# A fused diffusion-trunk layer on eight cores: the opening rebuilt (bf16 modulation with standing weights, other staging places, casts in the order of their data)

## The chip, the cores and the metric

The kernel runs on the eight cores of one Trainium2 chip. Each core works on its own inputs and nothing is exchanged between them. The metric is device time in microseconds (us) of the slowest core. A profiled execution is described by its span, which is the time from the first to the last instruction on one core.

## The reference

Every core computes one layer for one latent sequence (2048 tokens) and two prompt sequences (256 tokens each), 1024 features wide. Cut to what matters here:

```python
mod = silu(cond) @ w_ada + b_ada                   # cond: 1024, w_ada: 1024 x 3072
shift, scale, gate = split(mod, 3)
h = rmsnorm(x, norm_g) * (1 + scale) + shift
u, v, g_a, c_q, c_kv, k_rope, g_b = split(h @ w_in)   # 512,512,512,256,128,64,512
a_out = gelu(u) * (w_s mixed over 128-token chunks of rmsnorm(gelu(v), g_v) + b_s) * silu(g_a)
q = rmsnorm(c_q) @ w_uq;  ckv = rmsnorm(c_kv)      # low-rank attention, 4 heads
attn = softmax(q . keys(ckv, k_rope, cached context)) . values
y = rmsnorm(x + gate * (concat(a_out, attn * silu(g_b)) @ w_o), final_g)
```

Outputs are `y` for prompts and latents and the prompts' new `ckv` and `k_rope`. Two condition vectors are used on each core: column 0 for the latents, column 1 for the prompts.

## The kernel before, in words

**Two phases.** Phase A projects the tokens in five groups of 512 tokens. Group 0 holds the two prompts, groups 1 to 4 the latents. Phase B is the latents' attention in 160 units and the output projection. Every engine has a program of its own and walks through the same hand-written list of steps, `PLAN_A` (line 55, built with `group_plan` from line 30) and then `PLAN_B`. An engine does its part of a step and skips steps in which it has none. Engines meet only through semaphores: `F_full` counts the results that PE has completed in six PSUM banks used in turn, `F_done` their release, `T_full` and the `T_done` pair do the same for two banks of transposes, and `d_...` counts a transfer's landing.

**The steps of a group** are, in the order of the plan: `v` (four token tiles, GELU by ACT, then on POOL a square and a product with `g_v`, on DVE a sum), `u` (four, GELU by ACT), `ck` (four, the low-rank part, squares by ACT), `ckr` (the norms of `ck`), `vr` (the norms of `v`), `ga` (SiLU by ACT, product with `u` on POOL), `ctr` (transposes of the normalised low-rank parts; ACT copies `cqnT`), `gb`, `qr`, `q` and `mix`. `xst` is the statistics and the scaling of the next group's input tiles: ACT squares two tiles (line 704) and computes the inverse root, DVE scales them (line 890). It comes in two halves. `trk` is the transposing of the scaled tiles by PE (line 437) and their modulation into `hT`, even ones by DVE (line 920) and odd ones by ACT (line 723).

**The opening** is what stands ahead of group 0, and group 0 itself:

- SP's queue loads, in order: the conditions, `x` tiles 0 and 1, three pieces of `w_ada`, then tiles 2 and 3 (each waits until DVE has scaled an earlier tile) among the other five pieces, small vectors, and the five parts of `w_in` in the order v, u, ck, ga, gb. All weights come as f32 into places that the kernel needs only later (`ada_st`, `win_st`, from line 259). Behind gb follow `g_v_bc` (line 1301), `kvg_bc`, and the inputs of group 1.
- `mod` (line 412): PE multiplies in f32, the condition (128 x 2) is the standing operand and each 128 x 2048 piece of `w_ada` streams past it in four matmuls of 512 columns. The result has two rows and 2048 columns. `modT` (line 425) turns it by 16 f32 matmuls of two columns, after ACT and DVE have copied it out of PSUM. DVE then makes scale and shift (`g1T`, `shT`).
- POOL's queue loads and casts to bf16 on the way: the key and query factors (`w_uqnT`, `w_ukT`), the cached context (`ckv_tok`, `krt`), `w_sT`, `b_s`, `w_v`, and the rotary tables `csk` and `csq`, all issued in the first 9 us.
- `wprep` multiplies the two factors (line 445), `cache` transposes the cached context (lines 454 and 456). Both stand ahead of group 0.
- `cast` turns a part of `w_in` into bf16: its first half by DVE (line 881), its second by ACT (line 692). PE waits for both halves before the part's first use in group 0 (`need_w`).

```python
PLAN_A = [("mod",), ("xst", 0, 0), ("xst", 0, 1), ("modT",)] + [("trk", 0, q) for q in range(4)]
PLAN_A += [("wprep",), ("cache",)]
```

## Time and profile before

| | us |
|---|---|
| median of three runs (lowest, highest) | 673.24 (671.21, 675.63) |
| the profiled execution's own time | 674.21 |
| its span, slowest core (core 2) | 672.2 |
| span of the eight cores | 665.2 to 672.2 |
| PE busy in the span | 586.8 (87%) |
| DVE, ACT, POOL busy | 402.6, 369.5, 119.2 |

All the rows shown below are of core 2. Engines are PE (matmuls), PEld (its weight loads), DVE, ACT, POOL and SP. A timeline's row gives start, duration, engine, line, operation, output and inputs, the number of instructions that it merges, and in brackets the idle time ahead of it with what ended that. PEclk is the granted TensorE clock as a share of 2.4 GHz.

### The profile page before, as it was taken

The numbers are of one execution on the slowest core, as the hardware profiler recorded it, in microseconds if no ns is written. First come the engines' busy times: TensorE is split into PE (matmuls) and PEld (weight loads), VectorE is DVE, ScalarE is ACT, GpSimd is POOL, SyncE is SP. The second block draws the span as 40 slices with busy tenths as digits, with TensorE's granted clock in tenths as the row PEclk, the third lists the DMA queues.
The fourth block names the chain that finished last, engine by engine and source line by source line (L and its number), as shares of the span: only waits on it lengthen the run. The fifth ranks groups of instructions, "written<-read, shape, count | busy, mean of one in ns | idle before, by whom it ended". The sixth has DMA issues, their size and how long they took to land.

```text
span 672.2 us, 9626 instructions; the slowest of 8 cores (665.2 to 672.2 us)
## 1 busy us (share of the span) xinstructions
PE 586.8 (87%) x2697; PEld 236.1 (35%) x2748; DVE 402.6 (60%) x513; ACT 369.5 (55%) x585; POOL 119.2 (18%) x171
## 2 busy tenths in 40 slices
PE   1897857999997997997899998899999999999774
PEld 0135323435443543443333333333333333333221
DVE  1004246353436516514586899998979797988644
ACT  3103655475456456444465666667767677676422
POOL 4000063423347255156300000000000000000000
PEclk9998968988997999998899999999999999999867
...
DMA packets 19906, 63.36 MB, mean 94 GB/s; under 512 B 4496, under 2 KB 5520, under 8 KB 17808
## 3 DMA queue, kind: packets, MB, share of 16 engines
...
## 4 chain that ended last, share of the span: by engine, by line
PE 68%; DMA 9%; ACT 7%; DVE 7%; issue 6%; POOL 2%; SPq 0%; ACTq 0%; DVEq 0%; POOLq 0%
PE p_M L664 11%; PE p_O L613 10%; PE p_A L392 9%; PE p_A L589 9%; PE p_A L593 6%; DMA s_g_v_bc<-g_v 3%; PE p_O L392 3%; PE p_A L401 3%; DMA s_aout<-w_ada 3%; DVE s_accD L1109 3%; PE p_M L637 2%; PE p_A L412 2%; ACT s_xn L704 2%; PE p_O L401 2%; PE p_M L437 2%
## 5 line engine op out<-in xcount | busy, mean ns | idle before, releaser
L832 ACT ACTIVATE s_PT<-p_A 128x1024 bf16<-128x1024 f32 x160 | 163.5, 1023 | 88.9 <-PE p_A L593 64.1
L1109 DVE TENSOR_TENSOR s_accD<-s_accD,s_PT 128x1024 f32<-128x1024 f32 x152 | 185.8, 1222 | 20.1 <-ACT s_PT L832 10.2
L613 PE MATMUL p_O<-s_PT,s_ckv_tok 128*128 128x512 bf16 x310 | 93.8, 381 | 8.8 <-ACT s_PT L832 5.5
L589 PE MATMUL p_A<-s_QpT,s_ckvT 128*128 128x512 bf16 x313 | 94.5, 382 | 0.6
L593 PE MATMUL p_A<-s_QrR,s_KrT 64*128 64x512 bf16 x256 | 50.2, 388 | 0.0
L890 DVE TENSOR_SCALAR s_xn<-s_xin,s_rst 128x1024 bf16<-128x1024 f32 x20 | 14.7, 774 | 53.7 <-ACT s_rst L683 53.7
L589 PEld LDWEIGHTS p_A<-s_QpT,s_ckvT 128*128 128x128 bf16 x320 | 30.9, 98 | 39.0 <-issue 2.9
L664 PE MATMUL p_M<-s_w_gate,s_aout 128*128 128x512 bf16 x125 | 35.3, 403 | 8.1 <-DVE s_sgb L1122 4.1
L613 PEld LDWEIGHTS p_O<-s_PT,s_ckv_tok 128*128 128x128 bf16 x320 | 24.9, 97 | 49.1 <-issue 33.0
L960 DVE TENSOR_REDUCE s_ss<-s_sga 128x4 f32<-128x512 f32 x20 | 13.7, 685 | 45.6 <-POOL s_sga L1194 45.6
L704 ACT ACTIVATE s_xn<-s_xin 128x1024 bf16<-128x1024 f32 x20 | 21.0, 1054 | 33.6 <-DMA s_xin<-xp 19.6
L1194 POOL TENSOR_TENSOR s_sga<-s_vt 128x512 f32<-128x512 f32 x20 | 20.8, 1038 | 93.1 <-ACT s_vt L740 93.1
L1154 DVE TENSOR_TENSOR s_yres<-p_M,s_xres 128x512 f32<-128x512 f32 x32 | 22.0, 689 | 24.2 <-PE p_M L664 17.1
L392 PE MATMUL p_A<-s_hT,s_w_in_ga 128*128 128x512 bf16 x108 | 28.8, 421 | 8.3 <-DVE s_QrU L981 8.1
L664 PE MATMUL p_M<-s_w_gate,s_sgb 128*128 128x512 bf16 x124 | 34.3, 399 | 0.6 <-issue 0.5
L856 ACT ACTIVATE s_sqj<-s_yres 128x1024 bf16<-128x1024 f32 x20 | 21.1, 1053 | 21.2 <-DVE s_yres L1154 21.2
L1228 POOL TENSOR_TENSOR s_ut<-s_ut,s_sga 128x512 f32<-128x512 f32 x20 | 27.2, 1379 | 25.4 <-ACT s_sga L780 25.4
L593 PEld LDWEIGHTS p_A<-s_QrR,s_KrT 64*128 64x128 bf16 x256 | 12.3, 93 | 55.0 <-issue 55.0
L1199 POOL TENSOR_TENSOR s_vt<-s_vt,s_g_v_bc 128x512 f32<-128x512 f32 x20 | 25.3, 1267 | 16.8 <-DMA s_g_v_bc<-g_v 14.1
L392 PE MATMUL p_A<-s_hT,s_w_in_u 128*128 128x512 bf16 x117 | 26.6, 379 | 0.2
L1163 DVE SCALAR_TENSOR_TENSOR s_yres<-s_yres,s_rst,s_final_g_bc 128x1024 f32<-128x1024 f32 x20 | 25.6, 1278 | 0.7 <-ACT s_rst L683 0.7
L401 PE MATMUL p_A<-s_w_in_v,s_hT 128*128 128x512 bf16 x99 | 23.0, 379 | 2.9 <-ACT s_w_in_v L692 2.7
...
## 6 DMA issues: line engine op xcount, KB each, us to landing
...
```

The source lines that it names most:

```text
L392: ins = pe.matmul(bank, lhsT=w_in[key][:, kc * 512 + h * 128:kc * 512 + (h + 1) * 128], rhs=hT[g % 2][:, kc * 512:(kc + 1) * 512], start=( ...
L401: ins = pe.matmul(bank[:, 0:n], lhsT=hT[g % 2][:, kc * 512 + t * 128:kc * 512 + (t + 1) * 128], rhs=w_in[key][:, kc * n:(kc + 1) * n], sta ...
L589: pe.matmul(ps[:, hh * 512:(hh + 1) * 512], lhsT=ckvT[:, k0:k0 + 128], rhs=QpT[:, q0:q0 + 512], start=True, stop=False)
L593: ins = pe.matmul(ps[:, hh * 512:(hh + 1) * 512], lhsT=KrT[hh * 64:hh * 64 + 64, k0:k0 + 128], rhs=Qr[hh * 64:hh * 64 + 64, r0:r0 + 512], ...
L613: ins = pe.matmul(psO[:, hh * 512:(hh + 1) * 512], lhsT=ckv_tok[:, c * 128:(c + 1) * 128], rhs=PT[U % 4][:, hh * 512:(hh + 1) * 512], star ...
L664: ins = pe.matmul(bank, lhsT=src[:, o:o + 128], rhs=(w_o if ob == 0 else w_og)[:, kc * D + n * 512:kc * D + (n + 1) * 512], start=(kc == 0 ...
L704: ins = act.activation(out=xn[t][:], in_=xin[n % 2][:], func=AF.Square, scale=1.0 / 32.0, accum_out=ss[:, n:n + 1])
L832: act.activation(out=PT[U % 4][:, :], in_=psA[U % 2][:, :], func=AF.Exp).then_inc(a_exp, 1)
L1109: dve.tensor_tensor(out=ad[:, :], in0=ad[:, :], in1=PT[U % 4][:, :], op=ALU.add).then_inc(v_acc, 1)
L1163: dve.scalar_tensor_tensor(out=y[:, :], in0=y[:, :], scalar=rst[:, 140 + r:141 + r], in1=final_g_bc[:, :], op0=ALU.mult, op1=ALU.mult).the ...
L1199: pool.tensor_tensor(out=vt[t][:, :], in0=vt[t][:, :], in1=g_v_bc[:, :], op=ALU.mult).then_inc(p_vg, 1)
L1228: pool.tensor_tensor(out=ut[:, h * 512:(h + 1) * 512], in0=ut[:, h * 512:(h + 1) * 512], in1=sga[h % 2][:, :], op=ALU.mult).then_inc(p_tg, 1)
```

## The change

The opening is rebuilt in five respects.

1. **Modulation.** DVE and POOL each cast one half (1024 columns) of each `w_ada` piece to bf16 into `ada_b` (two places in `hT[1]`). PE then uses 16 blocks of 128 x 128 of it as standing operands and streams the two condition columns past each. The result has 128 rows, and `modT`, its copies and its 16 matmuls are gone. `mod` is eight steps, one for each piece, and `xst(0,1)` stands behind the fourth.
2. **Queues.** `w_uqnT` and `w_ukT` come over SP's queue as f32 and are cast by POOL. The cached context and `w_v` are issued by POOL in group 1, `csk` and `csq` behind POOL's part of `v` in group 0, and `g_v_bc` and `kvg_bc` by SP directly behind the v part of `w_in`.
3. **Staging places.** u and ck trade places. Tiles 6 and 7 of the input have places of their own (`xfar`, in `QrR`), so that SP can issue tiles 4 to 7 around gb.
4. **Plan of group 0.** It is written out by hand, with `wprep` behind `u`, `xst(1,0)` behind `vr`, `xst(1,1)` behind the last `gb`, and the `trk` steps of group 1 among the `mix` steps. `cache` moves to group 2.
5. **Casts.** They stand later and one by one: ACT's u ahead of the last `v`, ck behind the second `u`, ga ahead of the third `ck`, gb behind the second `ga`.

```diff
@@ group_plan
+    if g == 0:
+        out = [("v", 0, t) for t in range(4)] + [("u", 0, h) for h in range(4)] + [("wprep",)]
+        out += [("ck", 0, t) for t in range(4)] + [("ckr", 0), ("vr", 0), ("xst", 1, 0)]
+        out += [("ga", 0, 0), ("ga", 0, 1), ("ga", 0, 2), ("ctr", 0), ("ga", 0, 3), ("qr", 0, 0), ("gb", 0, 0),
+                ("q", 0, 0), ("gb", 0, 1), ("q", 0, 1), ("gb", 0, 2), ("qr", 0, 1), ("gb", 0, 3),
+                ("xst", 1, 1), ("mix", 0, 0), ("q", 0, 2), ("trk", 1, 0), ("mix", 0, 1), ("trk", 1, 1), ("q", 0, 3),
+                ("mix", 0, 2), ("trk", 1, 2), ("mix", 0, 3), ("trk", 1, 3)]
+        return out
...
+    if g == 2:
+        out.append(("cache",))
@@
-PLAN_A = [("mod",), ("xst", 0, 0), ("xst", 0, 1), ("modT",)] + [("trk", 0, q) for q in range(4)]
-PLAN_A += [("wprep",), ("cache",)]
+PLAN_A = [("mod", kc) for kc in range(8)] + [("modx",)] + [("trk", 0, q) for q in range(4)]
+PLAN_A.insert(0, ("xst", 0, 0))
+PLAN_A.insert(5, ("xst", 0, 1))
@@ staging
-        win_st = {"v": (ada_st[0], ada_st[1]), "u": (ada_st[4], ada_st[5]), "ck": (ada_st[2], ada_st[3]),
+        win_st = {"v": (ada_st[0], ada_st[1]), "u": (ada_st[2], ada_st[3]), "ck": (ada_st[4], ada_st[5]),
...
+        xfar = [ada_st[2][:, 0:D], ada_st[2][:, D:2 * D]]
+        ada_b = [hT[1][:, 0:2048], hT[1][:, 2048:4096]]
@@ PE, step mod
-                            ins = pe.matmul(banks[n][0:2, :], lhsT=sc_f[:, kc * 2:kc * 2 + 2],
-                                            rhs=ada_st[kc][:, n * 512:(n + 1) * 512], start=(kc == 0),
+                    pe.wait_ge(v_mc, kc + 1)
+                    pe.wait_ge(p_mc, kc + 1)
                     for c in range(16):
+                        ins = pe.matmul(banks[0][:, c * 2:c * 2 + 2],
+                                        lhsT=ada_b[kc % 2][:, c * 128:(c + 1) * 128],
+                                        rhs=sc_b[:, kc * 2:kc * 2 + 2], start=(kc == 0 and c == 0),
+                                        stop=(kc == 7), skip_group_check=True)
+                    ins.then_inc(e_ada, 1)
@@ ACT
                     if g == 0 and t == 0:
                         cast("v")
+                    if g == 0 and t == 3:
                         cast("u")
...
-                    if g == 0 and h == 3:
+                    if g == 0 and h == 1:
                         cast("ck")
-                        cast("ga")
-                        cast("gb")
...
+                    if g == 0 and t == 2:
+                        cast("ga")
...
+                    if g == 0 and h == 1:
+                        cast("gb")
@@ POOL
+            for kc in range(8):
+                pool.wait_ge(d_ada[kc], 16)
+                if kc >= 2:
+                    pool.wait_ge(e_ada, kc - 1)
+                pool.tensor_copy(out=ada_b[kc % 2][:, 1024:2048], in_=ada_st[kc][:, 1024:2048]).then_inc(p_mc, 1)
...
+                elif kind == "wprep":
+                    pool.wait_ge(d_uqn, 16)
+                    pool.tensor_copy(out=w_uqnT, in_=w_uqn_st).then_inc(p_wc, 1)
...
+                    if g == 0:
+                        pool.dma_start(out=csk[:, :], in_=csk_d).then_inc(d_csk, 16)
+                        for i in (1, 2):
+                            pool.dma_start(out=csq[i % 2][:, :],
+                                           in_=csq_d[:, (i - 1) * 1024:i * 1024]).then_inc(d_csq[i % 2], 16)
@@ SP
             load_w("v")
+            sp.dma_start(out=g_v_bc[:], in_=g_v_d.partition_broadcast(128)).then_inc(d_gv, 16)
...
+            sp.wait_ge(e_ada, 8)
             load_w("ga")
+            load_x(4)
+            load_x(5)
             sp.wait_ge(v_cast, 1)
             sp.wait_ge(a_cast, 1)
             load_w("gb")
-            sp.dma_start(out=g_v_bc[:], in_=g_v_d.partition_broadcast(128)).then_inc(d_gv, 16)
...
+            load_x(6)
+            load_x(7)
```

DVE's half casts of `w_ada` stand in its part of the `mod` steps. Its casts of v and u stand ahead of the first `v`, ck behind the last `v`, ga ahead of `ckr` and gb behind `vr`.

On PE, at the very start of the program, the rows of the kernel before are these (`s_QpT`, `s_QrR`, `s_QrU`, `s_aout` and `s_sgb` are the staging places of `w_ada`, `s_rk` holds the f32 identity):

```order
L412 MATMUL p_A<-s_QpT,s_sc_f 2x512 x8
L412 MATMUL p_A<-s_QrR,s_sc_f 2x512 x4
L412 MATMUL p_A<-s_QrU,s_sc_f 2x512 x4
L412 MATMUL p_A<-s_aout,s_sc_f 2x512 x8
L412 MATMUL p_A<-s_sgb,s_sc_f 2x512 x8
L425 MATMUL p_O<-s_rk,s_ut 128x2 x16
L437 MATMUL p_M<-s_ident_b,s_xn 128x128 x32
L445 MATMUL p_O<-s_vt 128x128 x4
L445 MATMUL p_A<-s_vt 128x128 x4
```

In the changed kernel the same place reads:

```order
L442 MATMUL p_A<-s_sc_b,s_hT 128x2 x128
L456 MATMUL p_M<-s_ident_b,s_xn 128x128 x32
L429 MATMUL p_A<-s_w_in_v,s_hT 128x512 x24
L429 MATMUL p_O<-s_w_in_v,s_hT 128x512 x8
L420 MATMUL p_O<-s_hT,s_w_in_u 128x512 x8
```

The 32 matmuls of 512 columns and the 16 turning ones have become 128 of two columns, and `wprep` and `cache` no longer stand between the transposes and the v part.

On ACT, in group 0 from the norms of `ck` up to the first gates, the rows before are these (line 681 and 683 are the inverse root, line 704 the squares of input tiles, line 780 the SiLU of `ga`, line 797 the copy `cqnT`, line 791 the SiLU of `gb`):

```order
L681 ACTIVATE s_ss<-s_ss 128x8
L683 ACTIVATE s_rst<-s_ss 128x8
L704 ACTIVATE s_xn,s_ss<-s_xin 128x1024 x2
L681 ACTIVATE s_ss<-s_ss 128x2
L683 ACTIVATE s_rst<-s_ss 128x2
L681 ACTIVATE s_ss<-s_ss 128x16
L683 ACTIVATE s_rst<-s_ss 128x16
L780 ACTIVATE s_sga<-p_A 128x512 x3
L797 ACTIVATE s_cqnT<-p_M 128x1024
L780 ACTIVATE s_sga<-p_O 128x512
L791 ACTIVATE s_p_sgb<-p_O 128x512
```

In the changed kernel ACT reads, from the second `ga` on (line 710 is the cast, 722 the squares, 736 the modulation into `hT`, 802 the SiLU of `gb`, 818 a copy of `q`):

```order
L789 ACTIVATE s_sga<-p_O 128x512
L710 ACTIVATE s_w_in_gb<-s_QpT 128x2048
L789 ACTIVATE s_sga<-p_O 128x512
L808 ACTIVATE s_cqnT<-p_M 128x1024
L789 ACTIVATE s_sga<-p_A 128x512
L802 ACTIVATE s_p_sgb<-p_A 128x512
L818 ACTIVATE s_QpT<-p_A 128x512
L802 ACTIVATE s_p_sgb<-p_O 128x512
L802 ACTIVATE s_p_sgb<-p_A 128x512 x2
L722 ACTIVATE s_xn,s_ss<-s_QrR 128x1024 x2
L699 ACTIVATE s_ss<-s_ss 128x2
L701 ACTIVATE s_rst<-s_ss 128x2
```

The cast of gb has moved to a place between the second and the third `ga`, ahead of `cqnT`, and the squares of tiles 6 and 7 have moved from ahead of the first `ga` to behind the last `gb`.

On SP's queue, from the last small vector to the inputs of group 1, the rows before are these:

```order
L1290 DMA s_vt<-w_uqr 128x512
L1273 DMA s_QpT<-w_in_v 128x2048 x2
L1273 DMA s_aout<-w_in_u 128x2048 x2
L1273 DMA s_QrR<-w_in_ck 128x1792
L1273 DMA s_QrU<-w_in_ck 128x1792
L1273 DMA s_sgb<-w_in_ga 128x2048 x2
L1273 DMA s_QpT<-w_in_gb 128x2048 x2
L1301 DMA s_g_v_bc<-g_v 128x512
L1302 DMA s_kvg_bc<-kv_norm_g 128x128
L1265 DMA s_xin<-xs 128x1024 x4
```

and in the changed kernel:

```order
L1312 DMA s_QpT<-w_in_v 128x2048 x2
L1332 DMA s_g_v_bc<-g_v 128x512
L1333 DMA s_kvg_bc<-kv_norm_g 128x128
L1312 DMA s_QrR<-w_in_u 128x2048
L1312 DMA s_QrU<-w_in_u 128x2048
L1336 DMA s_KrT<-w_uqnT 128x1024
L1337 DMA s_ckvT<-w_ukT 128x512
L1312 DMA s_aout<-w_in_ck 128x1792 x2
L1312 DMA s_sgb<-w_in_ga 128x2048 x2
L1304 DMA s_xin<-xs 128x1024 x2
L1312 DMA s_QpT<-w_in_gb 128x2048 x2
L1304 DMA s_QrR<-xs 128x1024 x2
```

The broadcast of `g_v` has moved ahead of eight weight pieces, the two factors have joined this queue, and two input tiles stand ahead of gb.

## Rows read from the trace of the kernel before

**Rows 1.** The page's first line: span of the slowest core

```profile
span 672.2 us, 9626 instructions; the slowest of 8 cores (665.2 to 672.2 us)
```

**Rows 2.** Stretches of core 2: us, busy per engine, PEclk, DMA share, GB/s

```profile
14.00:33.00 19.00, 16.37 (x33) 2.86 (x34) 1.38 (x2) 2.70 (x6) 0.00 (x0) 1.00 1.03 320
50.00:65.00 15.00, 11.45 (x81) 8.67 (x83) 8.34 (x23) 4.69 (x5) 0.00 (x0) 0.79 1.01 287
57.00:61.00 4.00, 1.33 (x21) 1.11 (x20) 3.89 (x12) 3.25 (x3) 0.00 (x0) 1.00 1.01 291
95.00:99.00 4.00, 3.73 (x12) 1.56 (x13) 2.47 (x10) 0.00 (x0) 2.66 (x12) 0.50 0.68 212
123.00:190.00 67.00, 65.26 (x336) 31.24 (x341) 26.39 (x53) 37.47 (x77) 27.92 (x38) 0.92 0.12 36
```

**Rows 3.** Chain that ended last: start, us, what

```profile
32.99 13.91 PE p_A L412 x32
...
47.71 5.39 PE p_O L425 x32
...
61.60 22.86 DMA s_g_v_bc<-g_v
```

**Rows 4.** Timeline of PE: start, us, instruction, idle before and its releaser

```profile
61.14 5.12 PE L401 MATMUL p_A<-s_w_in_v,s_hT 128*128 128x512 bf16 x23 [2.71 <-ACT s_w_in_v L692]
...
95.27 3.57 PE L392 MATMUL p_A<-s_hT,s_w_in_ga 128*128 128x512 bf16 x8 [8.12 <-DVE s_QrU L981]
...
107.92 1.01 PE L498 MATMUL p_A<-s_cqnT,s_w_qr 128*128 128x512 bf16 x2 [3.81 <-ACT s_cqnT L797]
...
121.48 5.34 PE L401 MATMUL p_A<-s_w_in_v,s_hT 128*128 128x512 bf16 x23
```

**Rows 5.** Timeline of ACT

```profile
57.43 1.45 ACT L723 ACTIVATE s_hT<-p_M,s_shT,s_g1T 128x512 bf16<-128x512 bf16 x2 [0.91 <-PE p_M L437]
58.77 1.91 ACT L692 ACTIVATE s_w_in_v<-s_QpT 128x2048 bf16<-128x2048 f32 x1
...
67.49 1.28 ACT L740 ACT_TABLE_LOAD   x1
...
82.88 1.91 ACT L692 ACTIVATE s_w_in_gb<-s_QpT 128x2048 bf16<-128x2048 f32 x1 [3.17 <-DMA s_QpT<-w_in_gb]
...
99.34 1.06 ACT L704 ACTIVATE s_xn<-s_xin 128x1024 bf16<-128x1024 f32 x1 [5.99 <-DMA s_xin<-xs]
...
104.05 1.08 ACT L780 ACTIVATE s_sga<-p_A 128x512 f32<-128x512 f32 x2
...
106.75 1.02 ACT L797 ACTIVATE s_cqnT<-p_M 128x1024 bf16<-128x1024 bf16 x1
```

**Rows 6.** Timeline of DVE

```profile
57.38 1.22 DVE L881 CAST s_w_in_v<-s_QpT 128x2048 bf16<-128x2048 f32 x1
...
68.58 1.09 DVE L881 CAST s_w_in_ck<-s_QrR 128x1792 bf16<-128x1792 f32 x1 [5.28 <-DMA s_QrR<-w_in_ck]
...
102.43 1.41 DVE L890 TENSOR_SCALAR s_xn<-s_xin,s_rst 128x1024 bf16<-128x1024 f32 x2 [4.96 <-ACT s_rst L683]
```

**Rows 7.** Timeline of POOL

```profile
84.65 1.27 POOL L1199 TENSOR_TENSOR s_vt<-s_vt,s_g_v_bc 128x512 f32<-128x512 f32 x1 [14.09 <-DMA s_g_v_bc<-g_v]
85.88 1.04 POOL L1194 TENSOR_TENSOR s_sga<-s_vt 128x512 f32<-128x512 f32 x1
...
95.33 0.29 POOL L1214 CAST s_ckv_tok<-s_QrU 128x128 bf16<-128x128 f32 x1 [2.19 <-DVE s_QrU L981]
95.56 0.23 POOL L1215 CAST s_krt<-s_QrU 128x64 bf16<-128x64 f32 x1
```

**Rows 8.** Line 1184, the two table loads on the software queue

```profile
L1184 POOL DMA_DIRECT2D s_csq<-csq x2: 591/595/599, 7.5 to 8.1; - x2
...
DMA to landing us min/median/max: 53.8/55.7/57.6
```

**Rows 9.** Timeline of all engines ahead of 57 us, one row of PE

```profile
56.67 0.61 PE L437 MATMUL p_M<-s_ident_b,s_xn 128*128 128x128 bf16 x8 [0.32 <-ACT s_hT L723]
```

More of the change, by code:

```diff
@@ L128, in __init__ @@
             k = st[0]
-            if k == "mod":
-                for i in range(4):
-                    self.F[("mod", i)] = len(self.F)
+            if k == "modx":
+                self.F[("mod",)] = len(self.F)
             elif k == "wprep":
@@ L220, in build_program @@
         krt4 = sb("krt", [128, 512], BF16, sa)
+        krc4 = aout[:, 6144:6656]
+        krc = [krc4[:, i * 128:(i + 1) * 128] for i in range(4)]
         krt = [krt4[:, i * 128:(i + 1) * 128] for i in range(4)]
@@ L925, in vector_program @@
                 elif kind == "wprep":
-                    cast("v")
                     dve.wait_ge(d_small, 48)
@@ L962, in vector_program @@
                                       axis=AX.X).then_inc(v_vs, 1)
+                    if g == 0 and t == 3:
+                        cast("ck")
                 elif kind == "ckr":
                     g = step[1]
+                    if g == 0:
+                        cast("ga")
+                    if g == 1:
+                        dve.wait_ge(v_wqr, 1)
                     dve.wait_ge(a_rck, g + 1)
```

140 lines of the change are left out of this document (69 added, 71 removed).

## The prediction

> **What bounds the kernel now.** I read the page first: on the slowest core the span is 672.2 us [rows 1]. The profiled execution took 674.21 us, so 2.0 us lie outside its span; that is 0.1% above the median shown, 673.24. The sum below is made against 674.21. Second come the stretches. From 123 to 190 us PE is busy for 65.26 of 67 us [rows 2]: once group 1 runs, PE sets the pace, so what the opening saves should reach the end unless something later consumes it. Ahead of that the queues carry 320 GB/s at a DMA share of 1.03 [rows 2], so the opening is bound by bytes for much of its length. Third comes the chain that ended last. It shows where the opening does not even use its bytes: 13.91 us of f32 modulation matmuls on the last four pieces, 5.39 us of turning the result, and 22.86 us for one broadcast, `g_v`, which was issued behind all weights [rows 3]. Fourth come the timelines. PE starts v of group 0 at 61.14, has idled 8.12 us at 95.27, starts the first product with `cqnT` at 107.92 and v of group 1 at 121.48 [rows 4]. POOL waited 14.09 us for `g_v` and began at 84.65 [rows 7], and everything up to 107.92 stands behind that. So I forecast one number, the time at which v of group 1 starts, and carry the difference to the end.
>
> **Landing times.** With the software queue at work the queues together carry 320 GB/s [rows 2]. From the landing of the first half of ck (DVE waited for it until 68.58, [rows 6]) to that of the second half of gb (ACT waited until 82.88, [rows 5]) SP's queue alone brought 5.11 MB in 14.3 us, 357 GB/s. I take 335 GB/s. Ahead of the last `w_ada` piece stand four input tiles (2.10 MB) and eight pieces (8.39 MB). I count from 4.8 us, my estimate for issue and first bytes, and an error in it shifts all landings alike. They need 31.3 us: the last piece lands at 36 us (34 to 39, by the two rates).
>
> **Modulation.** Removed are the f32 matmuls (32.99 to 46.90), the copies and the turning, which ends at 53.10 [rows 3]. Added for each piece: a DVE half cast, half of 1.22, 0.6 us [rows 6]; a POOL half cast, which no row shows. POOL's casts of 128 and 64 columns take 0.29 and 0.23 us [rows 7], which is 0.17 and 0.94 ns a column, so 1.1 us for 1024; the upper end is twice a 512-column product, 2.1 us. One behind the other with DVE's they are 1.7 us; I take 1.85, ends 1.1 and 2.7. Then 16 weight loads with tiny matmuls: the nearest row is eight transposes in 0.61 us at the upper clock level [rows 9], so 0.9 us, or 1.8 at the lower; I take 1.8, because PE does little in between. All this is under the 3.1 us in which a piece arrives, so it hides behind the transfers for seven pieces and shows once: modulation ends at 36 + 0.3 + 1.85 + 1.8 = 40 us. Before, 8.0 us passed from the end of the turning (53.10) to v (61.14): scale and shift, transposes, four modulations into `hT`, ACT's cast of 1.91. The same stands here, so v starts at 48.2 us (46 to 51), 12.9 earlier. v's second half lands at about 43, so it does not wait for data.
>
> A first rule of the Trainium skill bears on the split cast. SBUF — State Buffer, the section on the two sides of SBUF, says that VectorE and GpSimd share one port pair as an exclusive lock, so that a DVE cast of f32 in SBUF and a POOL instruction exclude each other. By it the two halves of a piece run one after the other, 1.7 us, and the split saves little; side by side they would take 1.1 and modulation would end 0.6 us earlier. No row of before has the two casts together.
>
> **Group 0 up to the first product with cqnT.** PE needs some 0.22 us for a 512-column matmul at the upper level (23 in 5.12 us, [rows 4]); after 8.12 us of idleness eight took 3.57 us instead of 1.73 at a granted clock of 0.50 [rows 2, 4]. For v I add 1.2 us for this (0 to 2.4). ACT now casts u between the third and fourth `v`: third v full at 54.6, GELU 0.6, cast 1.91, so u starts at 57.5 instead of 56.3; u takes 6.9 us, `wprep` 0.5, ck 6.0: ck ends at 70.9. POOL's part of v starts at 52.4 at once, as `g_v` is here at 45: four times 1.27 + 1.04 and small gaps [rows 7], to 62.0, then two casts to 64. The 14.09 us wait goes. Late next is ACT: from 68.7 the cast of ga (1.91), small operations on `ck` and two inverse roots (2.5 us, an estimate from 0.54 us for an activation of 512 columns), a table load (1.28), the squares of tiles 4 and 5 up to DVE's scaling (99.34 to 102.43, 3.1 us), a table load and two SiLUs (1.28 + 1.08) [rows 5, 6]. ACT stands at its cast of gb at 79.8 us.
>
> Does gb lie there by then? 23.15 MB stand up to its end, which at 335 GB/s is 74 us. But `csk` and `csq` are issued at 64 and cast on the way. Before, they were the last of the software queue and landed at up to 8.1 + 57.6 = 65.7 [rows 8]; while they ran, both queues together carried 287 GB/s [rows 2], of which some 50 were theirs (0.78 MB in 15 us). SP's queue then has 235 GB/s: the last 2.95 MB take 12.6 us, and gb is complete at 77.6, at the 202 GB/s that I get with the whole loss against 335 put on SP's queue, at 79.6. So cast and data meet at 80 us (77 to 84). Cast 1.91, SiLU 0.5, copy `cqnT` 1.02: the product with `cqnT` starts at 84 us, 24 earlier than 107.92.
>
> **The end of group 0.** Here the new plan costs. Before, 13.6 us passed from 107.92 to 121.48, PE without a gap worth naming. Now `xst(1,1)` stands behind the last `gb` on ACT, and the transposes of group 1 wait for all four scaled tiles. From 84.0: two products and four `gb`, two `q`, one `qr` 9.1 us and 0.9 for the clock: 94.0. SiLU 0.6, squares and root 3.1, a table load 1.28 because the table changes, DVE's scaling 1.41 [rows 5, 6]: 100.5 us. PE has only a `mix` and a `q` for that time and idles about 5 us. Then four transposes with four modulations, of which ACT's two take 1.45 us each and block a bank each [rows 5]: transposes and `mix` in between at the lower clock 2.8, ACT 1.45, PE 3.6 beside it to the last transpose with the first ACT piece hidden, ACT again, together 8.0 us. v of group 1 starts at 108.5 us.
>
> **The sum.** 121.5 − 108.5 = 13.0 us. The transposes and copies of `cache`, 8 x 0.056 us at the pace of [rows 9], move from a stretch in which PE idled (2.71 us ahead of 61.14, [rows 4]) into group 2, where PE is busy: −0.5. POOL's four issues in group 1 lie in a stretch where it waits for ACT and cost nothing; if that cover is gone they cost under 3 us once. 674.2 − 12.5 = 661.7, so 662 us.
>
> A second rule, TensorE: Matmul & The Clock Gate, the part on PE-mode transposes, says that transposes do not count as PE work for its clock. By it v of group 0 would begin at the lower level after a modulation of tiny matmuls and transposes. The trace disagrees: after tiny matmuls and a stretch of transposes the clock granted from 57 to 61 us is 1.00 and the transposes at 56.67 take 76 ns each [rows 2, 9]. By the rule the 2.4 us end of my term holds, by the row its lower end, with gb's landing hiding most of either.
>
> **The rivals.**
> - *The bytes rule, no change.* If `csk` and `csq` hold SP's queue so hard that gb is complete at 90 us or later, all behind it shifts: v of group 1 at 118.5, 671 us. For it speaks the slow pair of [rows 8], 54 and 58 us from issue to landing. Against it: they spent most of that behind others of their queue, and the 287 GB/s.
> - *The end packs as before.* If PE did not idle for `xst(1,1)`, v of group 1 would start at 84 + 13.6, 651 us. Against it stands the order on ACT: the squares cannot run ahead of the last `gb`.
> - *Slower: the clock stays low.* PE now loads and idles for 35 us in turn and enters v at 1.2 GHz. If the lower level stayed through group 0, its 26.7 us of matmuls up to the last `ga` double, and the 13.6 us behind them too: v of group 1 at 48.2 + 53.4 + 27.2 + 5 = 134 us, 687 us. Each microsecond of full-rate work at that level costs one, so it decides against the change once some 20 us of v, u, ck and ga run at it. Against it: at 95.27 the clock was back within 5 us, 0.50 in 95 to 99 and eight matmuls at full pace behind [rows 2, 4]. The same page of the skill says that the clock falls when PE waits for data between short bursts, which is what the new modulation does; it gives this rival its entry, not its length.
>
> **How the numbers follow.** Forecast 0.72, 662 us, its own range 657 to 668 (landing of `w_ada` ±2.5, gb 77 to 84, clock 2.4, the POOL cast 0.9). Bytes 0.15, 671. Packing 0.07, 651. Clock 0.06, 687. The range reaches from 655 to 671. A measurement of this kernel tells about 1%, 6.7 us, from no change. Faster by over 1% is below 666.5: most of the forecast and the packing, 0.77; within 1% 0.17; slower 0.06.
>
> **What would show it.** Right: PE's last two-column matmul at 38 to 43 us; v at 46 to 51; POOL's first product with `g_v` with no wait; ACT's cast of gb starting at 77 to 84; a PE gap of about 5 us ended by DVE's scaling ahead of the transposes of group 1; v of group 1 at 105 to 113; the same 551 us from there to the end. Wrong: a granted clock of 0.5 through v and u, gb landing after 86, no such PE gap, or a tail from v of group 1 longer than 553 us.

## The result, and the profile after

The changed kernel takes 669.33 us (median), 0.9929 of the time before (95% interval 0.9904 to 0.9954): by that ratio 4.8 us less, where 12.5 us (1.85%) were forecast. In some executions one die runs at a lower clock; the median takes in three such of 16 (736 us and more), while every ratio here counts undisturbed executions alone, at least four of each kernel. The profiled execution took 670.16 us, with a span of 668.6 us on core 6. The sum ahead was made on core 2, so the rows below are of core 2 unless said otherwise. First the spans of the cores:

```profile
core 1: 659.2 us, clock 0.961
core 2: 662.6 us, clock 0.955
...
core 6: 668.6 us, clock 0.947
```

The timeline of PE, with the same places as [rows 3, 4]:

```profile
39.69 0.57 PE L442 MATMUL p_A<-s_sc_b,s_hT 128*128 128x2 bf16 x16 [2.33 <-POOL s_hT L1203]
...
48.66 1.91 PE L429 MATMUL p_A<-s_w_in_v,s_hT 128*128 128x512 bf16 x4 [3.92 <-ACT s_w_in_v L710]
...
58.50 1.89 PE L420 MATMUL p_O<-s_hT,s_w_in_u 128*128 128x512 bf16 x8 [0.91 <-ACT s_w_in_u L710]
...
84.39 0.27 PE L499 MATMUL p_M<-s_ident_b,s_ckv_tok 128*128 128x128 bf16 x1 [4.77 <-POOL s_krt L1252]
...
85.19 3.62 PE L420 MATMUL p_A<-s_hT,s_w_in_ga 128*128 128x512 bf16 x8
88.61 1.06 PE L516 MATMUL p_A<-s_cqnT,s_w_qr 128*128 128x512 bf16 x2
...
104.70 1.01 PE L456 MATMUL p_M<-s_ident_b,s_xn 128*128 128x128 bf16 x8 [5.33 <-DVE s_xn L901]
...
114.14 3.57 PE L429 MATMUL p_A<-s_w_in_v,s_hT 128*128 128x512 bf16 x8 [1.79 <-ACT s_hT L736]
117.50 3.71 PE L429 MATMUL p_O<-s_w_in_v,s_hT 128*128 128x512 bf16 x15
```

The modulation ends at 40.3 us instead of 53.1, and v of group 0 starts 12.5 us earlier than in [rows 4]. At the first product with `cqnT` the lead is 19.3 us (88.61 against 107.92), 4.6 us short of the forecast, and at v of group 1 it has shrunk to 7.3 us (114.14 against 121.48). Three losses stand in these rows: 4.77 us for the cast context (`krt`), 5.33 us for the scaled tiles of group 1, and the matmuls at half rate behind each of them (at 85.19 eight of 512 columns in 3.62 us, where the eight of 58.50 take 1.89). The first eight of v of group 1 are slow too, 3.57 us, and that cost falls behind 114.14: in [rows 4] the first 23 take 5.34 us, here 7.1.

The timeline of ACT, against [rows 5]:

```profile
56.45 1.90 ACT L710 ACTIVATE s_w_in_u<-s_QrU 128x2048 bf16<-128x2048 f32 x1
...
80.29 0.60 ACT L789 ACTIVATE s_sga<-p_A 128x512 f32<-128x512 f32 x1
80.78 0.59 ACT L789 ACTIVATE s_sga<-p_O 128x512 f32<-128x512 f32 x1
83.86 1.91 ACT L710 ACTIVATE s_w_in_gb<-s_QpT 128x2048 bf16<-128x2048 f32 x1 [2.49 <-DMA s_QpT<-w_in_gb]
85.68 0.58 ACT L789 ACTIVATE s_sga<-p_O 128x512 f32<-128x512 f32 x1
86.16 1.01 ACT L808 ACTIVATE s_cqnT<-p_M 128x1024 bf16<-128x1024 bf16 x1
```

ACT is at gb at 81.4 us, and the data are there at 83.86. Over the eight cores ACT casts gb at 81.9 to 86.9 us. On core 6 the same two rows show the u part late as well:

```profile
58.43 1.91 ACT L710 ACTIVATE s_w_in_u<-s_QrU 128x2048 bf16<-128x2048 f32 x1 [2.40 <-DMA s_QrU<-w_in_u]
...
86.84 1.91 ACT L710 ACTIVATE s_w_in_gb<-s_QpT 128x2048 bf16<-128x2048 f32 x1 [1.54 <-DMA s_QpT<-w_in_gb]
```

The timelines of POOL and of DVE, against [rows 7] and [rows 6]:

```profile
53.98 1.04 POOL L1214 TENSOR_TENSOR s_sga<-s_vt 128x512 f32<-128x512 f32 x1 [13.29 <-ACT s_vt L751]
55.16 1.27 POOL L1219 TENSOR_TENSOR s_vt<-s_vt,s_g_v_bc 128x512 f32<-128x512 f32 x1
...
78.60 0.29 POOL L1250 CAST s_ckv_tok<-s_QrU 128x128 bf16<-128x128 f32 x1
...
79.38 3.56 POOL L1250 CAST s_ckv_tok<-s_QrU 128x128 bf16<-128x128 f32 x1
82.89 0.69 POOL L1251 CAST s_krt<-s_QrU 128x64 bf16<-128x64 f32 x1
83.53 0.71 POOL L1252 CAST s_krt<-s_QrU 128x64 bf16<-128x64 f32 x1
84.21 3.72 POOL L1264 TENSOR_TENSOR s_ut<-s_ut,s_sga 128x512 f32<-128x512 f32 x3
```

```profile
79.17 2.49 DVE L1029 TENSOR_TENSOR s_vn<-s_vt,s_rst 128x512 bf16<-128x512 f32 x4
81.57 1.22 DVE L892 CAST s_w_in_gb<-s_QpT 128x2048 bf16<-128x2048 f32 x1
82.71 1.44 DVE L901 TENSOR_SCALAR s_xn<-s_xin,s_rst 128x1024 bf16<-128x1024 f32 x2
```

The wait of 14.09 us for `g_v` [rows 7] is gone. But the fourth cast of 128 columns takes 3.56 us, where its three predecessors take 0.29 us. It ends when DVE's four products and its cast of gb are over, and the two casts after it are slow until DVE's scaling ends at 84.15. Three things wait for it: PE's transposes at 84.39, then POOL's products of `ga`, then (through them) ACT's third SiLU, behind which `cqnT` is queued. By an estimate from its row, the first of POOL's three products was over at 85.5 us (84.21 and a third of 3.72). ACT's cast of gb ended at 85.77, and the SiLU began at 85.68. Two limits end within 0.3 us of each other.

Last, stretches of core 2, to set beside [rows 2] (us, busy per engine, PEclk, DMA share, GB/s):

```profile
42.00:45.00 3.00, 2.02 (x16) 1.55 (x16) 1.73 (x4) 1.55 (x3) 0.00 (x0) 1.00 1.00 236
45.00:48.00 3.00, 0.00 (x0) 0.00 (x0) 0.74 (x1) 3.00 (x3) 0.00 (x0) 1.00 1.09 188
57.00:61.00 4.00, 3.09 (x15) 1.29 (x14) 1.37 (x2) 2.36 (x3) 3.71 (x4) 1.00 0.98 332
66.00:75.00 9.00, 8.63 (x49) 4.51 (x51) 3.69 (x9) 5.71 (x19) 1.69 (x4) 1.00 1.03 305
75.00:81.00 6.00, 4.10 (x24) 1.69 (x22) 4.97 (x16) 5.59 (x14) 3.57 (x10) 1.00 1.02 217
84.00:88.00 4.00, 3.61 (x15) 1.90 (x16) 0.91 (x3) 3.17 (x3) 3.93 (x4) 0.50 0.70 225
104.50:114.00 9.50, 7.42 (x48) 4.87 (x49) 5.30 (x9) 2.89 (x4) 0.00 (x0) 0.50 0.34 110
114.00:118.00 4.00, 3.86 (x10) 1.41 (x11) 0.00 (x0) 0.15 (x1) 0.00 (x0) 0.54 0.02 4
```

The DMA share stays near 1, and yet the rate falls twice: to 188 GB/s where the two broadcasts are on the queue, and to 217 GB/s where the tables are cast on the way. The granted clock is 0.50 behind each of PE's two long waits, and 0.54 over the first 4 us of v of group 1.

In one profiled execution each, v of group 1 starts at 119.8 to 122.1 us before (median 121.4) and at 111.3 to 116.2 us after (median 113.4, core 6 the latest). From there to the end, the tail, the cores take 545.1 to 550.7 us before (median 546.4) and 544.2 to 552.4 us after (median 548.1). I use these two numbers, start of v of group 1 and tail, for every experiment.

### The profile page after: what moved, and what is told of

Same layout as the page of the kernel before. It is cut to its first block, busy times and chain, and to the rows that moved or that the text cites. A ratio compares the mean times of both kernels' runs of the same rounds, so it can differ in the third digit from the quotient of the medians.

```text
span 668.6 us, 9775 instructions; the slowest of 8 cores (657.6 to 668.6 us)
## 1 busy us (share of the span) xinstructions
PE 566.2 (85%) x2780; PEld 231.0 (35%) x2780; DVE 409.0 (61%) x520; ACT 369.8 (55%) x584; POOL 136.2 (20%) x179
## 3 DMA queue, kind: packets, MB, share of 16 engines
q1 hardware_dynamic: 15120, 57.11, 25.5%
## 4 chain that ended last, share of the span: by engine, by line
PE 63%; DMA 10%; DVE 7%; ACT 7%; issue 6%; SPq 5%; POOL 1%; ACTq 0%; DVEq 0%; POOLq 0%
PE p_O L631 10%; PE p_M L682 9%; PE p_A L607 9%; PE p_A L420 9%; DMA s_xin<-xs 7%; PE p_A L611 6%; PE p_O L420 4%; PE p_A L429 4%; DVE s_accD L1136 3%; SPq L1312 3%; PE p_M L655 2%; ACT s_xn L722 2%; PE p_O L429 2%; DMA s_QpT<-w_ada 1%; DMA ys<-s_yres 1%
## 5 line engine op out<-in xcount | busy, mean ns | idle before, releaser
L631 PE MATMUL p_O<-s_PT,s_ckv_tok 128*128 128x512 bf16 x320 | 96.6, 384 | 6.9 <-ACT s_PT L843 4.5
L607 PE MATMUL p_A<-s_QpT,s_ckvT 128*128 128x512 bf16 x320 | 97.1, 386 | 1.5 <-DVE s_aout L1096 1.3
L442 PE MATMUL p_A<-s_sc_b,s_hT 128*128 128x2 bf16 x128 | 4.5, 165 | 35.4 <-POOL s_hT L1203 20.6
L722 ACT ACTIVATE s_xn<-s_xin 128x1024 bf16<-128x1024 f32 x18 | 18.9, 1053 | 23.3 <-DMA s_xin<-xp 15.2
L429 PE MATMUL p_A<-s_w_in_v,s_hT 128*128 128x512 bf16 x104 | 26.7, 414 | 5.9 <-ACT s_w_in_v L710 4.1
L736 ACT ACTIVATE s_hT<-p_M,s_shT,s_g1T 128x512 bf16<-128x512 bf16 x20 | 14.4, 775 | 23.5 <-PE p_M L456 23.5
```

The source lines that it names most:

```text
L429: ins = pe.matmul(bank[:, 0:n], lhsT=hT[g % 2][:, kc * 512 + t * 128:kc * 512 + (t + 1) * 128], rhs=w_in[key][:, kc * n:(kc + 1) * n], sta ...
L607: pe.matmul(ps[:, hh * 512:(hh + 1) * 512], lhsT=ckvT[:, k0:k0 + 128], rhs=QpT[:, q0:q0 + 512], start=True, stop=False)
L631: ins = pe.matmul(psO[:, hh * 512:(hh + 1) * 512], lhsT=ckv_tok[:, c * 128:(c + 1) * 128], rhs=PT[U % 4][:, hh * 512:(hh + 1) * 512], star ...
L722: ins = act.activation(out=xn[t][:], in_=x_tile(n), func=AF.Square, scale=1.0 / 32.0, accum_out=ss[:, n:n + 1])
```

## The experiments

The theory: the opening stands ahead of `cqnT` at two limits that end close to each other, the landing of gb and POOL held up by DVE, so that either hides the other. A third limit is the late `xst(1,1)`. The rivals are named in each expectation. Ratios are against the kernel before, run on the same chip, each with its 95% interval. Two kernels of these experiments are compared by v of group 1 first, as their ratios lie within each other's intervals in several cases.

**1. Parts of the change alone.** Into the kernel before, only the early broadcasts:

```diff
             load_w("v")
+            sp.dma_start(out=g_v_bc[:], in_=g_v_d.partition_broadcast(128)).then_inc(d_gv, 16)
+            sp.dma_start(out=kvg_bc[:], in_=kvg_d.partition_broadcast(128)).then_inc(d_kvg, 16)
             sp.wait_ge(e_ada, 6)
```

> The kernel before with one edit: the broadcasts of g_v and kv_norm_g are issued directly behind the v part of w_in. Theory A (the opening before was held by its data and by ACT's order, and POOL's wait of 14.1 us for g_v lay beside another wait): ACT still stands at the squares of input tile 4, which lands near 86 us, and the norms of ck follow that, so POOL's wait goes but v of group 1 starts only 2 to 3 us earlier, ratio to before 0.996 (0.993 to 0.999). Theory B (the chain of waits read plainly, the g_v transfer sets the opening): v of group 1 starts 10 us or more earlier, ratio 0.985 or lower.

Measured: 0.9957 (0.9937 to 0.9977), v of group 1 at a median of 119.9 us. The wait of 14 us for `g_v` is worth 1.5 us at v of group 1. The two casts of ACT on core 2 show why:

```profile
71.56 1.91 ACT L692 ACTIVATE s_w_in_u<-s_aout 128x2048 bf16<-128x2048 f32 x1 [10.24 <-DMA s_aout<-w_in_u]
...
88.83 1.91 ACT L692 ACTIVATE s_w_in_gb<-s_QpT 128x2048 bf16<-128x2048 f32 x1 [1.13 <-DMA s_QpT<-w_in_gb]
```

On core 2 u is cast 6.0 us later than in the kernel before (65.56), and gb also 6.0 us later than in [rows 5]. From 51 to 57 us the queues carry 141 GB/s, where they carry 236 in the kernel before. Core 2 is one of the two cores where this is largest. Over the eight cores ACT casts u at a median of 67.5 us instead of 65.2, and gb at 85.4 instead of 83.0. From its cast of gb to `cqnT` core 2 needs 18.1 us instead of 23.9, and the later landing takes that back. Moving the broadcasts forward moves the weights behind them back.

The new modulation alone (the eight `mod` steps, the casts on DVE and POOL, no `modT`; all else as before):

```diff
-PLAN_A = [("mod",), ("xst", 0, 0), ("xst", 0, 1), ("modT",)] + [("trk", 0, q) for q in range(4)]
+PLAN_A = [("xst", 0, 0)] + [("mod", kc) for kc in range(4)] + [("xst", 0, 1)] + [("mod", kc) for kc in range(4, 8)]
+PLAN_A += [("modx",)] + [("trk", 0, q) for q in range(4)]
...
```

> The kernel before with the new modulation alone (bf16 half casts by DVE and POOL, standing weights, no turning step); queues, casts and the plan of group 0 as before. Theory A (bytes): modulation ends near 45 us instead of 53, but the second half of the v part of w_in lands near 56, so v of group 0 starts at 58 instead of 61 and everything behind still waits for g_v and the input tiles; ratio 1.000 (0.997 to 1.002). Theory B (modulation by PE was the bound): v of group 0 starts at 53 and the end comes 8 us earlier, ratio 0.988.

Measured: 1.0018 (0.9995 to 1.0041), v of group 0 at 57.1 to 60.2 us, v of group 1 at a median of 122.6. The modulation is over early, but the weights are not there: ACT's cast of v waits 4.72 us for them.

```profile
56.34 1.91 ACT L685 ACTIVATE s_w_in_v<-s_QpT 128x2048 bf16<-128x2048 f32 x1 [4.72 <-DMA s_QpT<-w_in_v]
```

Both together:

> The kernel before with both edits, the new modulation and the early broadcasts, and nothing else. Theory A: about the early broadcasts' gain again, 3 us, ratio 0.995 (0.992 to 0.999), since the casts of the weights stay in the order that the data set. Theory B (the two parts add up to nearly all of the change's gain): ratio 0.990 or lower.

Measured: 0.9990 (0.9980 to 1.0001), v of group 1 at a median of 119.1 us with one core at 123.4. So these two parts bring 0.1% of the gain of 0.7%. The rest needs what was changed beside them: the factors, the cached context and the tables out of the weights' way, and the new plan. Which of these carries it, no run separates.

**2. The split of the cast.** DVE casts all 2048 columns of a piece, POOL none:

```diff
-                    pe.wait_ge(p_mc, kc + 1)
...
-                    dve.tensor_copy(out=ada_b[kc % 2][:, 0:1024], in_=ada_st[kc][:, 0:1024]).then_inc(v_mc, 1)
+                    dve.tensor_copy(out=ada_b[kc % 2], in_=ada_st[kc]).then_inc(v_mc, 1)
...
-            for kc in range(8):
-                pool.wait_ge(d_ada[kc], 16)
...
-                pool.tensor_copy(out=ada_b[kc % 2][:, 1024:2048], in_=ada_st[kc][:, 1024:2048]).then_inc(p_mc, 1)
```

> The changed kernel with both halves of each w_ada piece cast by DVE in one instruction of 2048 columns, none by POOL. Theory A (the split saves nothing, the modulation hides behind its transfers): the cast takes 1.2 us instead of POOL's 1.57 beside DVE, modulation ends 0.3 us earlier, ratio 0.993 (0.991 to 0.995). Theory B (the split is needed): DVE's cast pushes the scaling of tiles 2 and 3 and modulation ends over 1 us later.

Measured: 0.9932 (0.9907 to 0.9957), v of group 0 at 47.7 to 49.1 us (after: 47.5 to 49.3). The split saves nothing: one cast of 2048 columns on DVE takes 1.23 us, and in the changed kernel POOL's half takes 1.57 us beside DVE's 0.69.

**3. The squares of tiles 6 and 7 earlier.** In the plan of group 0:

```diff
-        out += [("ga", 0, 0), ("ga", 0, 1), ("ga", 0, 2), ("ctr", 0), ("ga", 0, 3), ("qr", 0, 0), ("gb", 0, 0),
+        out += [("ga", 0, 0), ("ga", 0, 1), ("ga", 0, 2), ("ctr", 0), ("xst", 1, 1), ("ga", 0, 3), ("qr", 0, 0), ("gb", 0, 0),
...
-                ("xst", 1, 1), ("mix", 0, 0), ("q", 0, 2), ("trk", 1, 0), ("mix", 0, 1), ("trk", 1, 1), ("q", 0, 3),
+                ("mix", 0, 0), ("q", 0, 2), ("trk", 1, 0), ("mix", 0, 1), ("trk", 1, 1), ("q", 0, 3),
```

> The changed kernel with one edit: the step xst(1,1), the squares and scaling of input tiles 6 and 7, stands directly behind ctr in group 0 instead of behind the last gb. Theory A (PE's 5.3 us of idleness ahead of the transposes of group 1, and the lower clock behind it, are the price of that step's place): the gap goes, one more table load on ACT hides beside gb on PE, v of group 1 starts 5 to 7 us earlier on every core, ratio to the kernel before 0.984 (0.981 to 0.988) where the changed kernel has 0.993. Theory B (the tiles land too late for it, or ACT becomes the bound of the gb stretch): the wait moves ahead of gb, ratio 0.991 to 0.995.

Measured: 0.9812 (0.9784 to 0.9840), v of group 1 at a median of 105.9 us, 7.5 earlier. PE's waits from 60 to 125 us on core 2 (waiting engine and line, released by, us in total, times, longest):

```profile
PE p_M L499 <- POOL s_krt L1252: 4.8, 1, 4.8
PE p_A L429 <- ACT s_hT L736: 1.8, 1, 1.8
PE p_A L463 <- POOL s_ckvT L1225: 1.4, 1, 1.4
```

The gap of 5.3 us is gone. The transposes of group 1 run at full rate (eight in 0.61 us instead of 1.06), and the first eight matmuls of v do on six of eight cores, where it is two after the change. On core 2 they still take 3.49 us. The other wait, for `krt`, stands as before. This one step of the plan is worth about as much as the whole change: 7.5 us against 8.0 at v of group 1, and 1.2% against 0.7% by ratios, whose difference is not clear of noise.

**4. DVE out of POOL's way.** DVE casts its half of gb and does `vr` and `xst(1,0)` behind `ctr`, in an order of its own:

```diff
+PLAN_D = [s for s in PLAN_A if s not in (("vr", 0), ("xst", 1, 0))]
+_i = PLAN_D.index(("ctr", 0))
+PLAN_D[_i + 1:_i + 1] = [("vr", 0), ("xst", 1, 0)]
...
-            for step in PLAN_A:
+            for step in PLAN_D:
...
                 elif kind == "vr":
                     g = step[1]
+                    if g == 0:
+                        cast("gb")
...
-                    if g == 0:
-                        cast("gb")
```

> The changed kernel with one edit on DVE alone: in group 0 its cast of gb, its four products of vr and its scaling of input tiles 4 and 5 stand behind its copies of ctr instead of ahead of them. In the changed kernel POOL's last casts for krt took 3.6 us instead of 0.3 beside those DVE instructions, and PE waited 4.8 us for them. Theory A (DVE's instructions keep POOL out, but the copy cqnT behind the late gb cast is due at nearly the same time): POOL's casts take 0.3 us again, PE's wait for krt goes, and the first product with cqnT starts 0.5 to 1.5 us earlier; ratio to the kernel before 0.991 (0.988 to 0.994). Theory B (PE's wait of 4.8 us is the bound): 4 us or more, ratio 0.987 or lower. Theory C (POOL's long casts have another cause): they stay long.

Measured: 0.9915 (0.9882 to 0.9948). PE's wait for `krt` is 0.6 us on all cores instead of 2.7 to 4.8, and all of POOL's casts of 128 columns take 0.3 us, so DVE's work was what held them. But v of group 1 starts at a median of 114.2 us, no earlier. The wait has moved: PE now waits for `cqnT`, 2.2 to 6.5 us over the cores. ACT stands at gb sooner and waits for its landing on seven cores, until 82.8 to 88.9 us. On the eighth (core 5) gb was there at 81.8 us, and v of group 1 started at 110.0.

**5. The tables later.** POOL issues `csk` and `csq` behind its last product of `ga`:

```diff
                 elif kind == "ckr":
                     g = step[1]
-                    if g == 0:
-                        pool.dma_start(out=csk[:, :], in_=csk_d).then_inc(d_csk, 16)
...
                     pool.tensor_tensor(out=ut[:, h * 512:(h + 1) * 512], in0=ut[:, h * 512:(h + 1) * 512],
                                        in1=sga[h % 2][:, :], op=ALU.mult).then_inc(p_tg, 1)
+                    if g == 0 and h == 3:
+                        pool.dma_start(out=csk[:, :], in_=csk_d).then_inc(d_csk, 16)
...
```

> The changed kernel with one edit: the rotary tables csk and csq are issued by POOL behind its last product of ga in group 0, when gb has landed. Theory A (while the tables are cast on the way, SP's queue is slowed and gb lands 4 us late): the queues stay above 300 GB/s from 66 to 81 us, gb lands near 80 instead of 84 to 87, the cores that waited longest for it gain 2 to 3 us, the others little because PE still waits for krt; ratio 0.990 (0.987 to 0.993). Theory B (the tables cost the queue nothing beyond their bytes): gb lands at most 1.5 us earlier, ratio 0.992 to 0.994.

Measured: 0.9929 (0.9893 to 0.9965), v of group 1 at a median of 112.8 us. From 66 to 75 us the queues carry 335 to 348 GB/s instead of 295 to 315, and ACT waits for gb on no core. But `cqnT` still stands at 85.2 to 86.9 us on seven cores (the eighth had its u part late, at 60.5): ACT casts gb at 81.48 on core 2, and then its third SiLU waits 2.39 us for POOL's product of `ga`, which is behind the held-up casts.

```profile
81.48 1.91 ACT L710 ACTIVATE s_w_in_gb<-s_QpT 128x2048 bf16<-128x2048 f32 x1
85.78 0.60 ACT L789 ACTIVATE s_sga<-p_O 128x512 f32<-128x512 f32 x1 [2.39 <-POOL s_ut L1259]
86.27 1.02 ACT L808 ACTIVATE s_cqnT<-p_M 128x1024 bf16<-128x1024 bf16 x1
```

**6. Both together.** Edits 4 and 5 in one kernel:

> The changed kernel with two edits that each gave nothing alone: DVE casts its half of gb first and does vr(0) and xst(1,0) behind ctr, and csk and csq are issued behind POOL's last product of ga. xst(1,1) stays where the change put it. Theory A (cqnT waits for two things that end within 1 to 3 us of each other, the landing of gb and POOL's product of the first ga, which DVE's work on v, gb and the tiles holds up; only without both does it come earlier): ACT casts gb at 78 to 81 us and copies cqnT at 80 to 83 instead of 86.2, no wait of PE for krt above 1 us, v of group 1 at a median of 107 to 110 instead of 113.4, ratio 0.984 to 0.989 against 0.9915 and 0.9929 for the two edits alone and 0.9929 for the changed kernel. Rival B (something else sets cqnT, ACT's own order of work): cqnT at 85 or later, v of group 1 at 112 to 114, ratio 0.990 to 0.994. Rival C (what group 0 gains is eaten by the gap of PE ahead of the transposes of group 1, whose tiles 6 and 7 then have to be awaited): cqnT early but the gap at 8 us or more, ratio as with B.

Measured: 0.9879 (0.9855 to 0.9903), v of group 1 at a median of 108.9 us, `cqnT` at 82.9 to 83.8 us on all cores. Here PE's waits on core 2 from 60 to 125 us:

```profile
PE p_M L460 <- DVE s_xn L905: 5.3, 1, 5.3
PE p_A L520 <- ACT s_cqnT L812: 2.2, 1, 2.2
...
PE p_M L503 <- POOL s_krt L1251: 0.6, 1, 0.6
```

Alone, the one edit made v of group 1 0.9 us later and the other 0.6 us earlier; together they make it 4.5 us earlier. The intervals of the ratios of 4 and 6 overlap, so it is these starts, and `cqnT`, which is early on all eight cores, that carry the reading. The theory stands: there were two limits side by side.

**7. All three.** Edits 3, 4 and 5:

> The same two edits and, as a third, xst(1,1) directly behind ctr, where ACT squares tiles 6 and 7 ahead of the ga and gb of group 0. Theory A (three limits, of which the third is the idle PE of 5.3 us and its lower clock behind it): no wait of PE for the scaled tiles above 1 us, v of group 1 at a median of 101 to 103 (105.9 with the third edit alone), ratio 0.972 to 0.979. Rival B (with the third edit alone the squares already took the place of the waits ahead of cqnT, so that the other two save nothing more): v of group 1 at 105 to 106, ratio 0.980 to 0.983. Rival C (tiles 6 and 7 land behind gb and late, and ACT stands at their squares with ga and gb behind it): ACT waits for DMA over 2 us at the squares, v of group 1 at 104 to 108.

Measured: 0.9743 (0.9714 to 0.9773), 17.3 us less than before, v of group 1 at a median of 102.1 us. On core 2:

```profile
81.62 1.91 ACT L714 ACTIVATE s_w_in_gb<-s_QpT 128x2048 bf16<-128x2048 f32 x1
83.89 1.04 ACT L812 ACTIVATE s_cqnT<-p_M 128x1024 bf16<-128x1024 bf16 x1
84.80 1.08 ACT L726 ACTIVATE s_xn<-s_QrR 128x1024 bf16<-128x1024 f32 x1
```

The squares follow `cqnT` without a wait for their tiles. The starts of v of group 1 lie within 1.3 us of each other (101.5 to 102.7), where they lay 5.0 apart. In this execution the slowest core's span stands 1.9 us above the median core, but over the six executions of this kernel it is 4.7 on average, as after the change (4.8 over 14): the metric does not keep that evenness. This is the fastest kernel of the study, with experiment 8's last one within its interval. Which of edits 4 and 5 is needed beside edit 3, no run tells.

**8. The broadcasts.** First, replaced by plain rows of other weights of the same size. This kernel leaves out the two norm gains, so its results are not the layer's:

```diff
-            sp.dma_start(out=g_v_bc[:], in_=g_v_d.partition_broadcast(128)).then_inc(d_gv, 16)
+            sp.dma_start(out=g_v_bc[:], in_=w_uqr_d).then_inc(d_gv, 16)
-            sp.dma_start(out=kvg_bc[:], in_=kvg_d.partition_broadcast(128)).then_inc(d_kvg, 16)
+            sp.dma_start(out=kvg_bc[:], in_=w_ukT_d[:, 0:128]).then_inc(d_kvg, 16)
```

> The changed kernel with the two broadcasts (g_v and kv_norm_g, one row each read for all 128 partitions) replaced by plain loads of the same size from other weights, so its results are not the reference's. Theory A (a broadcast from one row slows the whole queue far beyond its 0.33 MB: the queues carried 236 and 188 GB/s from 42 to 48 us): these two stretches carry over 300 GB/s, u and gb land 2 to 3 us earlier, the slowest cores gain that; ratio 0.990 (0.987 to 0.993). Theory B (that dip has another cause, such as the software queue's w_sT): no difference in landing, ratio 0.993.

Measured: 0.9923 (0.9893 to 0.9953). From 42 to 54 us the cores carry 304 to 322 GB/s, where seven of eight carry 264 to 285 in the changed kernel. By an estimate from these rates, 40 GB/s over 12 us are 0.5 MB, 1.5 us of the queue. u is never late, ACT casts gb at 81.2 to 82.8 us on all cores, and v of group 1 starts at 111.6 to 114.2 us, a spread of 2.6 us instead of 5.0. The median gains 0.9 us only, and edit 5 had 0.6, which the hold-up of POOL explains for both. That the broadcasts make u late on the worst cores is not shown: experiments 2, 6 and 7 keep them, and there ACT waits at most 0.3 us for u on any core. The rate differs between cores as well. In the profiled executions of the seven kernels that have the new plan and the broadcasts behind v, 16 of 56 cores carry over 300 GB/s in these 12 us. Here all eight do. The tails of this kernel are 551.3 to 553.7 us, some 3.8 us longer than after the change; no run tells why, and its ratio is to be read with that.

Then, in the kernel with all three edits, the two true broadcasts moved behind u and the two factors:

```diff
             sp.dma_start(out=w_uk_st, in_=w_ukT_d).then_inc(d_uk, 16)
+            sp.dma_start(out=g_v_bc[:], in_=g_v_d.partition_broadcast(128)).then_inc(d_gv, 16)
+            sp.dma_start(out=kvg_bc[:], in_=kvg_d.partition_broadcast(128)).then_inc(d_kvg, 16)
```

> The kernel with all three edits, and the two broadcasts issued behind the u part and the two factors instead of behind v. Theory A (a broadcast of one row to 128 partitions keeps SP's queue well below its rate, 188 to 236 GB/s from 42 to 48 us, and what is queued behind it comes later; this is what makes u late on the slow cores): u is cast on all cores at 55 to 57 without a wait above 0.5 us for its landing, g_v lands at 50 to 55 and POOL's first product with it waits 1 us at most, the spread of v of group 1 over the cores falls below 4 us, and the slowest core gains 1 to 3 us on the kernel with three edits: ratio lower by 0.002 to 0.004. Rival B (the spread of the cores has another cause): spread and ratio as without the move, within 0.001. Rival C (g_v now comes too late and POOL holds up vr and gb): POOL waits over 2 us for g_v, v of group 1 later by 1 us or more.

Measured: 0.9771 (0.9740 to 0.9802), no better than with the three edits alone, and v of group 1 at 102.1 to 108.6 us. ACT waits for u on no core, but that holds in experiment 7 as well. The slow stretch moved with the broadcasts: on core 2 the queues now carry 303 GB/s from 42 to 48 us (after: 212) and 212 from 51 to 57 (after: 337). What it hit there was POOL, as rival C says. On all eight cores POOL waits for `g_v`, 1.4 to 4.1 us:

```profile
60.48 1.27 POOL L1223 TENSOR_TENSOR s_vt<-s_vt,s_g_v_bc 128x512 f32<-128x512 f32 x1 [4.06 <-DMA s_g_v_bc<-g_v]
```

My theory on this edit fell. Its premise (the broadcasts slow the queue) holds; its conclusion (so put them later) doesn't, since their consumer had only some 6 us of slack (landed at 49, taken at 55).

## Why the prediction was wrong, step by step

The time lies in the stated range of 655 to 671 us, but outside the forecast's own 657 to 668, and the gain of 0.5 to 1.0% is in the case that had 0.17.

- **Landing and modulation: the end right because errors cancelled.** The last `w_ada` piece landed at 37.95 us (36), the modulation ended at 40.3 (40). Against the 1.9 us of the landing stand 1.2 us less for the 16 small matmuls (0.57, taken as 1.8) and 0.3 less for the pair of casts (1.59, taken as 1.85), although POOL's half alone takes 1.34 to 1.57 us (1.1 was taken from rows of 128 and 64 columns). Each half holds up the other, but not fully. With DVE 0.02 us ahead the pair runs from 37.95 to 39.54, where 0.69 and 1.34 one behind the other are 2.03. Where POOL began first, at 28.52 us, DVE's half of 28.87 took 1.53 us instead of 0.69, and the pair 1.88.
- **v, u and ck: right, some small terms low.** v 48.66 (48.2), u 58.50 (57.5). The first 23 matmuls of v take 7.20 us instead of the 5.12 of [rows 4], 2.1 us more and within the bounds of 0 to 2.4. That it was the clock is not shown, since the granted clock reads 1.00 from 48 to 54 us on all cores. It reads 1.00 from 57 to 61 us too, and u has its full rate there (eight in 1.89 us), so the rival with the clock that stays low is out, and POOL's first product with `g_v` had no wait.
- **"ACT stands at its cast of gb at 79.8, gb complete at 77.6 to 79.6, taken at 80": failed.** ACT came at 81.4, gb at 83.86 on core 2 and up to 86.9. Three terms were too small. The queue was 1.9 us behind already at the last `w_ada` piece (37.95 against 36). Beside the tables both queues carried 305 and then 217 GB/s, 270 over the 15 us, where I had taken the 287 of [rows 2]: by an estimate 0.26 MB, 0.8 us. And the slow stretch of the two broadcasts, by the estimate of experiment 8 1.5 us of the queue, was not counted at all, only their 0.3 MB. Together that is 4.2 of the 4.3 to 6.3 us by which gb was late. The first product with `cqnT` came at 88.61 instead of 84. The copy `cqnT` was over at 87.17, 3.2 us late. The other 1.4 us are PE's: its fourth `ga` stood behind the wait for `krt` and ran at half rate.
- **A limit that the forecast did not have: POOL held by DVE.** No term of the part on group 0 has it. DVE's products of v, its cast of gb and its scaling had been elsewhere before; the new plan put them beside these casts. Experiment 5 shows that with gb in time `cqnT` would still not have come before 85. The Trainium skill, SBUF — State Buffer, section Who interferes with whom, states that a DVE instruction with two SBUF inputs holds a GpSimd instruction that reads SBUF off the shared port for its whole length. The trace agrees, 3.56 us instead of 0.29, and the cast stood through five DVE instructions in a row (79.17 to 82.79), not one. I had used that page of the Trainium skill for the modulation and did not carry it 40 us further.
- **"PE idles about 5 us": right, 5.33 us**, ended by DVE's scaling, on every core. From the first product with `cqnT` to v of group 1 it took 25.5 us (24.5). The gap was priced rightly, and experiment 3 shows that it was the largest single loss that a run tells of: 7.5 us with the half rate behind it, against 4.5 for the two limits of experiment 6.
- **"So I forecast one number and carry the difference to the end", with "the same 551 us": failed.** By medians v of group 1 comes 8.0 us earlier (13.0 forecast), and the tail is 1.7 us longer (0.5 forecast). The sum had no term for the clock at the start of the tail. In the kernel before all eight cores run the first 23 or 24 matmuls of v of group 1 in 5.34 us, at a granted clock of 1.00. After the change six cores take 3.4 to 3.6 us for the first eight, at 0.55 to 0.57 over 4 us, and the two that take 1.89 us have the two shortest tails, 544.8 and 544.2 us. The forecast also took the lead of one core for that of the slowest, which stands 4.8 us above the median core (mean of 14 executions) where it was 3.4 to 3.8 before. In the profiled execution, one of the longer ones, 8.5 us are missing to the forecast of 661.7. Core 2 is 5.6 us late at v of group 1 and has a tail 2.7 us shorter than the 551.2 that the sum gives. Core 6 adds 2.1 us at v of group 1 and 3.9 us of tail (its granted clock is 0.947 against 0.955), and 0.4 us less lie outside the span. The kernel before has a 14 us wait for `g_v` behind which a late landing of one core can disappear: its cores start v of group 1 within 2.3 us of each other, in experiment 1, where only that wait is gone, within 5.7.
- **Two readings of the rows.** "Everything up to 107.92 stands behind that", said of the wait for `g_v`, does not hold: experiment 1 takes the wait away and gains 1.5 us at v of group 1. No term of the sum hangs on it. And 0.056 us a transpose is not what [rows 9] give (0.61 / 8 = 0.076), which moves the sum by 0.2 us.

The rival by which the bytes rule was right in kind and too large in size: gb came at 82 to 87, not at 90. It also took gb's landing for the only limit, and by experiment 5 it was not.
